# Two raw slabs kept in the output's rows until K3, rotary tables in quarters, a fifth late split slab, and a changed turn order

**Profiler page.** One profiled execution on the slowest core, in us unless ns is written; L12 is line 12 of the kernel. 1 busy time (PEld: TensorE's weight loads), 2 busy tenths in 40 slices (PEclk: granted clock), 3 DMA queues, 4 the chain that ended last, 5 costly groups with the idle time before them and its releaser, 6 DMA issues.

```text
span 585.4 us, 8621 instructions; the slowest of 8 cores (577.0 to 585.4 us)
## 1 busy us (share of the span) xinstructions
PE 558.7 (95%) x3340; PEld 510.0 (87%) x3340; DVE 430.6 (74%) x631; ACT 275.8 (47%) x392; POOL 108.6 (19%) x80
## 2 busy tenths in 40 slices
PE   7989999899999999999999999999999999999993
PEld 6889999677899989989989989989988778888873
DVE  4595683787434777775877877777369889999997
ACT  4545322576432244244244244153257667686771
POOL 2000530003333007007006007008303300100000
PEclk9999999989999999999999999999999999999998
DMA  7748784898421238239239428337139999899921
GB/s 207 213 138 257 227 175 172 259 287 249 138 74 36 100 81 282 97 93 276 92 100 278 118 75 288 97 98 262 64 118 315 282 376 319 274 331 323 290 104 72
DMA packets 32584, 111.74 MB, mean 191 GB/s; under 512 B 3888, under 2 KB 6336, under 8 KB 32160
## 3 DMA queue, kind: packets, MB, share of 16 engines
q1 hardware_dynamic: 30240, 102.32, 55.6%
q0 software_dynamic: 2304, 8.88, 5.7%
HBM read 110.13 MB, written 1.05 MB: 190 GB/s over the span
## 4 chain that ended last, share of the span: by engine, by line
PE 71%; DVE 14%; DMA 7%; issue 3%; ACT 3%; POOL 1%; SPq 0%; DVEq 0%; ACTq 0%
PE banks L639 64%; DVE slab_lo L1001 5%; PE banks L753 3%; DMA raw<-in_x_t 3%; DMA raw<-in_w_slabs 2%; PE banks L834 2%; DMA bias_row<-in_b_rows 2%; ACT slab_hi L854 1%; DVE prob_t L1007 1%; PE banks L835 1%; ACT prob_t L860 1%; DVE y_prob L1254 1%; DVE x_lo L1001 1%; ACT banks L893 1%; DVE banks L1123 0%
## 5 line engine op out<-in xcount | busy, mean ns | idle before, releaser
L854 ACT CAST slab_hi<-raw 128x1024 fp32r<-128x1024 f32 (+2 forms) x163 | 151.4, 943 | 88.6 <-PE banks L639 54.9
L1001 DVE TENSOR_TENSOR slab_lo<-raw,slab_hi 128x1024 fp32r<-128x1024 f32 (+2 forms) x131 | 136.5, 1059 | 30.5 <-ACT slab_hi L854 15.7
L639 PE MATMUL banks<-slab_hi,x_hi 128*128 128x512 f32 (+3 forms) x360 | 137.0, 381 | 4.4 <-DVE slab_lo L1001 3.3
L639 PE MATMUL banks<-slab_hi,x_lo 128*128 128x512 f32 (+3 forms) x360 | 133.3, 370 | 0.0
L639 PE MATMUL banks<-slab_lo,x_hi 128*128 128x512 f32 (+3 forms) x360 | 132.7, 369 | 0.0
L608 POOL TENSOR_TENSOR slab_lo<-raw,slab_hi 128x1024 fp32r<-128x1024 f32 x32 | 76.7, 2419 | 255.5 <-ACT slab_hi L854 255.5
L639 PE MATMUL banks<-x_hi,slab_hi 128*128 128x384 f32 (+1 forms) x512 | 120.8, 312 | 0.1
L639 PE MATMUL banks<-x_hi,slab_lo 128*128 128x384 f32 (+1 forms) x512 | 119.3, 309 | 0.0
L639 PE MATMUL banks<-x_lo,slab_hi 128*128 128x384 f32 (+1 forms) x512 | 119.2, 309 | 0.0
L639 PEld LDWEIGHTS banks<-slab_hi,x_hi 128*128 128x128 f32 x360 | 68.1, 189 | 15.8 <-DVE slab_lo L1001 4.8
L639 PEld LDWEIGHTS banks<-x_hi,slab_hi 128*128 128x128 f32 x512 | 79.9, 188 | 1.2 <-POOL slab_lo L608 0.4
(11 more groups left out here) (185 smaller groups left out, 587.5 us busy)
## 6 DMA issues: line engine op xcount, KB each, us to landing
raw<-in_w_slabs SPq DMA_DIRECT2D x132, 512.0 KB, 5.5
x_home<-in_w_slabs SPq DMA_DIRECT2D x40, 512.0 KB, 9.2
raw<-in_x_t SPq DMA_DIRECT2D x15, 512.0 KB, 5.4
bias_row<-in_b_rows POOLq DMA_DIRECT2D x13, 256.0 KB, 5.9
raw<-in_w_first SPq DMA_DIRECT2D x16, 164.0 KB, 4.7
row<-in_x_own POOLq DMA_DIRECT2D x1, 1024.0 KB, 14.9
toeplitz<-in_toep POOLq DMA_DIRECT2D x8, 128.0 KB, 4.9
kv_b<-in_ln_g POOLq DMA_DIRECT2D x1, 1024.0 KB, 12.3
```

What stands on the lines that cost most here:

```text
L639: last = nc.tensor.matmul(o, ll if p == 2 else lh, rl if p == 1 else rh, start=first and p == 0 and opens, stop=final and p == 2 and closes)
L854: last = nc.scalar.copy(h, raw_of(n)[:, at])
L1001: last = nc.vector.tensor_tensor(l, raw_of(n)[:, at], f(h), ALU.subtract)
```

**Starting point.**

| what | before |
|---|---|
| median of 3 runs | 586.5 us |
| the profiled execution's own time | 587.22 us |
| its span on the slowest core (core 5) | 585.4 us |
| spans of the 8 cores | 577.0 to 585.4 us |
| TensorE matmul busy | 558.7 us (95%) |
| VectorE, ScalarE, GpSimd busy | 430.6, 275.8, 108.6 us |
| DMA moved, mean rate | 111.74 MB, 191 GB/s |
| granted TensorE clock, by core | 0.990 to 0.995 |

**Computes.**

```python
proj = x @ w_in + b_in                              # x: 1024 x 2048, f32
qa, ka, va, ga, qb, kb, vb, gb, qi, ki, wi = split(proj)
ya = chunk_relpos_attention(qa, ka, va, rel_bias)   # 8 band heads of 128, 640 keys for 128 rows
qb, kb, qi, ki = rope(...)                          # cos and sin tables from positions
yb = indexed_sparse_attention(qb, kb, vb, qi, ki, wi, 256)  # 8 heads, top 256 keys by an indexer
y = concat([ya * silu(ga), yb * silu(gb)]) @ w_out
ple = sigmoid(x @ w_pg + b_pg) * (p @ w_ple)
out = layer_norm(ALPHA * x + y + ple, ln_g, ln_b)
```

**Patch.** Two 512 KB raw buffers more lie in `row` and serve all slabs before K3; `x_own` is loaded into `row` at K3's second step in place of K0's start, and each slab's raw buffer is now the one used longest ago. The rotary tables are made in four parts of two tiles (at steps 3, 6, 9, 12 of `first`) in place of two parts of four (at 3 and 5). From QB1 on a fifth pair of split buffers, in x's old home, joins the four, and slabs are split one further ahead. The first turn (transposition of the probabilities) of band heads 1 to 7 comes one step sooner, so that the two turns of a head are two steps apart.

```diff
@@ -107,10 +107,17 @@
 
 
 
-RAW_SLOT = [n % RAW for n in range(LATE_SLAB)]
-for _n in range(LATE_SLAB, N_SLABS):
-    _m = (_n - LATE_SLAB) % (RAW + SPARE)
-    RAW_SLOT.append((LATE_SLAB + _m) % RAW if _m < RAW else _m)
+
+ROW_SLAB = FIRST_SLAB["K3"]
+RAW_SLOT, RAW_PREVIOUS, _users = [], [], {}
+for _n in range(N_SLABS):
+    _slots = list(range(RAW)) + ([RAW, RAW + 1] if _n < ROW_SLAB else [])
+    if _n >= LATE_SLAB:
+        _slots += range(RAW + 2, RAW + 2 + SPARE)
+    _slot = min(_slots, key=lambda i: (_users.get(i, LATE_SLAB - 1 if i >= RAW + 2 else i - RAW - 2), i))
+    RAW_SLOT.append(_slot)
+    RAW_PREVIOUS.append(_users.get(_slot))
+    _users[_slot] = _n
 RAW_TURN = [RAW_SLOT[:n + 1].count(RAW_SLOT[n]) for n in range(N_SLABS)]
 
 
@@ -173,7 +180,7 @@
             stages += [(end[b], ("v_evac", n)), (spare + 2 - (n == H_A - 1), ("v_turn", n, 0)), (spare + 3 + (0 < n < H_A - 1), ("v_turn", n, 1))]
             first, late = (k1 + 4, 0) if n == 0 else (start[b] + 1, 1)
             stages += [(first, ("scores", n)), (first + 1, ("least", n)), (first + 2, ("exp", n)), (first + 3, ("norm", n)), (first + 3, ("scale", n)),
-                       (first + 4 + late, ("turn", n, 0)), (first + 5 + late, ("turn", n, 1))]
+                       (first + 4, ("turn", n, 0)), (first + 5 + late, ("turn", n, 1))]
             at = v1 + 3 if n == 0 else end[b] + 6
             stages += [(at, ("pv", n)), (at + 1, ("pv_sum", n))]
         else:
@@ -258,7 +265,7 @@
 
 
 
-PLE_AT, TABLE_AT = 2, {3: 0, 5: 1}
+PLE_AT, TABLE_AT, TABLE_TILES = 2, {3: 0, 6: 1, 9: 2, 12: 3}, 2
 
 
 def hold(eng, sem, value):
@@ -379,7 +386,7 @@
     two = lambda ap: ap.rearrange("p (a q) -> p a q", a=2)
 
     const_in, pos_in, p_in = sem("const_in"), sem("pos_in"), sem("p_in")
-    raw_in = [sem(f"raw_in{i}") for i in range(RAW + SPARE)]
+    raw_in = [sem(f"raw_in{i}") for i in range(RAW + 2 + SPARE)]
     head_in, head_ok, first_half = sem("head_in"), sem("head_ok"), sem("first_half")
     idle_set, idle_done = sem("idle_set"), sem("idle_done")
     hi_ok, lo_ok, pool_lo_ok, slab_used = sem("hi_ok"), sem("lo_ok"), sem("pool_lo_ok"), sem("slab_used")
@@ -419,11 +426,19 @@
         slot = RAW_SLOT[n]
         if slot < RAW:
             return raw[:, slot, :]
+        if slot < RAW + 2:
+            return row[:, (slot - RAW) * SLAB:(slot - RAW + 1) * SLAB]
+        slot -= 2
         at = (slot - RAW) % 2 * X_COLS + B_AT["slabs"] + (slot - RAW) // 2 * SLAB
         return x_home[:, at:at + SLAB]
 
     def slab_parts(n):
 
+        if n >= LATE_SLAB:
+            n = LATE_SLAB + (n - LATE_SLAB) % (SPLIT + 1)
+            if n == LATE_SLAB + SPLIT:
+                at = slice(OWN - SLAB, OWN)
+                return x_hi[:, at], x_lo[:, at]
         slot = (FIRST_ITEMS - 1 - n) % SPLIT
         return hi[:, slot, :], lo[:, slot, :]
 
@@ -462,8 +477,13 @@
 
             if n > FIRST_ITEMS:
                 wait_used(eng, FIRST_ITEMS - (2 if n == FIRST_ITEMS + SPLIT - 1 else 3))
+        elif n < LATE_SLAB + SPLIT:
+            wait_used(eng, n - SPLIT)
+        elif n == LATE_SLAB + SPLIT:
+
+            eng.wait_ge(proj_done, DONE_AT["V7"])
         else:
-            wait_used(eng, n - SPLIT)
+            wait_used(eng, n - SPLIT - 1)
 
     def lead(step):
 
@@ -472,7 +492,7 @@
         if step[0] == "mm" and step[3] == max(j for _, j in steps_of(step[1])):
             n = FIRST_SLAB[step[1]] + step[2]
 
-            return min(n + 1 + LEAD, N_SLABS)
+            return min(n + 1 + LEAD + (n >= LATE_SLAB), N_SLABS)
         return 0
 
     def bias_free(eng, b):
@@ -540,12 +560,10 @@
         @block.sync
         def _(sp):
             def slab(n):
-                if n >= LATE_SLAB + RAW + SPARE:
-                    wait_lo(sp, n - RAW - SPARE)
-                elif n >= LATE_SLAB + RAW:
+                if RAW_PREVIOUS[n] is not None:
+                    wait_lo(sp, RAW_PREVIOUS[n])
+                elif RAW_SLOT[n] >= RAW + 2:
                     sp.wait_ge(proj_done, DONE_AT["V7"])
-                elif n >= RAW:
-                    wait_lo(sp, n - RAW)
                 if n == 1:
 
                     sp.dma_start(raw[:, 1, 0:EARLY], io["x_t"][0][:, 0:EARLY]).then_inc(head_in, 16)
@@ -594,7 +612,6 @@
                 pool.wait_ge(hi_ok, FIRST_ITEMS)
                 pool.dma_start(mask, io["key_mask"].partition_broadcast(P)).then_inc(late_in, 16)
                 pool.dma_start(band_mask, io["key_mask"][EARLY:].partition_broadcast(P)).then_inc(late_in, 16)
-                pool.dma_start(row[:], io["x_own"]).then_inc(x_own_in, 16)
                 bias_load(BIASED[0])
                 toep_load(0)
                 toep_load(1)
@@ -620,6 +637,11 @@
                 b, s = step[1], step[2:]
                 if s == (3, 0) and b in BIASED[1:]:
                     bias_load(b)
+                if b == "K3" and s == (1, 0):
+                    for n in range(ROW_SLAB):
+                        if RAW_SLOT[n] >= RAW and RAW_SLOT[n] not in RAW_SLOT[n + 1:ROW_SLAB]:
+                            wait_lo(pool, n)
+                    pool.dma_start(row[:], io["x_own"]).then_inc(x_own_in, 16)
                 if s == (1, 0) and kind(b) == "K" and number(b) >= 2:
                     toep_load(number(b))
                 if b == "OB0" and s == (2, 0):
@@ -877,7 +899,7 @@
                     if k - 1 in TABLE_AT:
                         n = TABLE_AT[k - 1]
                         act.wait_ge(arg_ok, n + 1)
-                        at = tab[:, :, 4 * n:4 * n + 4, :]
+                        at = tab[:, :, TABLE_TILES * n:TABLE_TILES * (n + 1), :]
                         nc.scalar.activation(at, at, ACT.Sin).then_inc(tab_ok, 1)
                 elif what == "ki_turn":
 
@@ -1012,8 +1034,8 @@
                 if n == 0:
                     dve.wait_ge(pos_in, 32)
                     ch.link(nc.vector.tensor_copy(pos[:], pos_i[:]))
-                tiles = slice(4 * n, 4 * n + 4)
-                each = [P, 4, FREQS]
+                tiles = slice(TABLE_TILES * n, TABLE_TILES * (n + 1))
+                each = [P, TABLE_TILES, FREQS]
                 ch.link(nc.vector.tensor_tensor(ang[:, tiles, :], freq[:].unsqueeze(1).broadcast_to(each),
                                                 pos[:, tiles].unsqueeze(2).broadcast_to(each), ALU.mult))
                 rotary_arguments(nc, ch.link, ang[:, tiles, :], turns[:, tiles, :], tab[:, 0, tiles, :], tab[:, 1, tiles, :]).then_inc(arg_ok, 1)
```

**Predicted.** TensorE was taken to bound the kernel, 558.7 of 585.4 us busy. Gains of 2.5, 2.5 and 0.5 us, 5.5 us off 586.5, gave 581.0 us, forecast as 581.5 for possible later waits; range 578.5 to 585.5 us.

**Effect.** New time over old: 0.9948, so faster.

The changed kernel took 584.07 us (median of 5 runs, 583.3 the lowest) against 586.69 us of the kernel before in the same runs: ratio 0.9948, 95% interval 0.993 to 0.9966. It is faster by 0.5%, 2.6 us by the medians.

A forecast was written before the change was run, and what follows sets the result against it.

The forecast's parts named there:

- The start: First 45 us: TensorE 9.5 us short of full pace; table quarters and two more raw buffers give 2.5 us back.
- The indexer's blocks: TensorE idle 2.95 us in one window; two slabs loaded ahead are worth up to 3.8 us, taken as 2.5 us.
- The turns and the fifth pair together: Long stretch (TensorE lacks 1.45 of 220 us) and late stage (busy 40.00 of 40 us): together some 0.5 us gained.
- The strongest way to a slower kernel: Earlier first turn finds seven heads' probabilities not ready, 0.5 us each; with VectorE's indexer order, 590 us; chance of slower 0.06.
- The load of x's own rows: Moves into a stretch with DMA to spare (0.48) and costs nothing.

**Why the prediction came near, and where it failed.**

The kernel became 0.5% faster, 584.07 against 586.69 us, where 581.5 us had been forecast, in a range of 578.5 to 585.5 us. The main cause: two raw buffers more, tables in quarters and earlier turns brought TensorE 6.3 us ahead by the end of the band heads' long stretch (383.4 in place of 389.7 us, mean of the cores), and the lead that came with the fifth split pair, one slab more split ahead, cost much of it again. With that lead and pair alone taken out, the same kernel took 581.72 us against 588.75 us of the kernel before, ratio 0.9872 (0.9832 to 0.9912) in place of 0.9948 (0.993 to 0.9966). By the ratios 0.76% or some 4.5 us were lost to it, where the two intervals leave 0.3 to 1.2%; by the traces it is 2.5 us at the first heads of group B, right behind block V7, less 0.7 us that the pair wins at the end. Added alone to the kernel before it cost 0.5% (ratio 1.0052, 1.0023 to 1.0081).

That the time fell within the range is in part luck: the start gave less than was counted and the lead cost what was not foreseen, but the turns gave 2.2 us and took 1.1 us of it back, where 0.5 us was counted for them and the pair together. In what follows stretches are means of the eight cores, and matmuls are counted in windows of 5 us, in which some count twice.

- **The start: 2.5 us back from quarters and buffers.** Right in kind, too large. TensorE reached full pace from 30 to 45 us (104 matmuls in place of 88), but matmul 500 came only 1.3 us sooner. Part of the gain went in the first 15 us, which hold 56 to 67 matmuls on the eight cores in place of 63 to 74; on core 5 TensorE waited there once for 3.4 us, where it had waited five times for at most 1.2 us, and the granted clock was 0.90 and 0.87 in the first two windows of 15 us, where it had been 1.00. The quarters alone gave 0.8 us by matmul 500 and a ratio of 0.9966; the raw buffers alone gave nothing there: they brought the 15 us window from 15 us on to full pace, and the tables in halves took it back in the next (82 matmuls).
- **The indexer's blocks: 2.5 us, up to 3.8 us, from two slabs loaded ahead.** Right: the stretch that holds them took 63.2 in place of 66.0 us, and with the raw buffers alone 63.7 us, ratio 0.9927 (0.9894 to 0.9961). From 105 to 120 us TensorE went from 50 to 62 matmuls on the eight cores to 62 or 63 on all, at the same DMA rate on average (287 and 290 GB/s), which fits slabs loaded ahead. The clock is part of the gain, as the prediction had it: before, six of the eight cores were granted 0.94 from 105 to 135 us, after the change all had 1.00.
- **The turns and the fifth pair together: some 0.5 us gained.** This step failed, on both. The turns won 2.2 us over the long stretch. The 1.45 us that TensorE was shown idle there were five waits, 0.3 us each in the list of waits, at the transposition of V that follows the two turns of a head: VectorE had not yet read the second turn. Between the starts of the matmuls each cost some 0.5 us, since the matmul before it still counted as busy. With the first turn a step sooner these waits are gone. They then lost 1.1 us at V7, where head 7's turn follows QB0's on one bank; with the earlier turns alone the ratio was 0.9979 (0.9954 to 1.0004), and the long stretch took 243.5 in place of 246.0 us. The fifth pair gained 0.7 us at the very end (the last 189 matmuls in 35.2 us in place of 35.9), and its lead lost 2.5 us at the first heads of group B, 23.0 us against 20.5 us without it.
- **The strongest way to a slower kernel: the earlier turns find no probabilities.** The wrong rival. No turn waited for them in the changed kernel. The danger was in the lead, for which the prediction named no price: it looked at a window, 520 to 560 us, in which TensorE was 40.00 of 40 us busy, and that lies behind the place where the lead does harm.
- **The load of x's own rows costs nothing at K3.** Nothing in the trace speaks against it; no run isolated it.

How the lead harms: ScalarE and VectorE each run the splits and the attention's steps in one fixed order. A greater lead puts each slab's split one step sooner in that order. From QB1's sixth slab on, the raw buffers lie in x's old home, whose loads can only be issued once V7 is done. A sooner split brings no sooner slab; it puts three of these slabs, not two, ahead of head 8's softmax in VectorE's order. Where the third was split only 9.2 to 10.4 us after the issue of the loads (four cores), the softmax began after 11.4 to 12.6 us in place of 9.4 to 9.6 us, and TensorE waited 4.3 to 4.6 us for the probabilities; where it was split after 6.7 to 7.3 us (the other four), the softmax began after 9.0 to 9.5 us and the wait was 1.9 to 3.1 us. The mean wait was 3.4 us, against 1.9 us with four pairs. On core 5 it then ran at a granted clock of 0.50 for 6.8 us, at 1.2 in place of 2.4 GHz, so that the wait was paid for again; all eight cores had such a fall, and none in the kernel before. The Trainium skill, page "TensorE: Matmul & The Clock Gate", Part 1, says that the gate sets the array's rate by how busy TensorE has been of late, at half or full; the 0.50 behind the wait agrees with that. That the lead and not the pair is at fault is shown by a kernel with all five pairs whose greater lead began 16 slabs later: ratio 0.9893 (0.9873 to 0.9913), with 20.4 us for the first heads of group B.

Open: why the third slab lands some 3 us later on half of the cores. And 1.3 us of the loss at the first heads of group B stay when the lead is taken out (20.5 us against 19.2). Most of them are three cores whose clock fell there (21.7 to 22.3 us); the other five took 19.3 to 20.1 us. The two raw buffers alone, which bring TensorE there early, had 19.6 us, the earlier turns alone, which do not, 20.0 us, each with two cores whose clock fell. What makes it fall on one core and not on another with the same wait is not shown.

**What to carry to other kernels.**

A lead is not only a count of buffers: on an engine that works in one fixed order, splitting ahead of what can have landed blocks the work behind it. Before the lead is made greater, count how many splits of slabs that cannot have landed yet come ahead of the next step that TensorE needs. Look for its harm at the place where a new set of buffers is first filled, not in the steady window behind it. And a stretch in which TensorE is all but fully busy by the records can still give back more than its idle time: compare the numbers of matmuls in equal windows, and look in the list of waits for a short one that comes back.

**What the runs showed of the hardware.**

The cost of one wait was not its length alone. In the changed kernel TensorE stood from about 448 to 452 us, and the granted clock was 0.60, 0.50, 0.50 and 0.70 in the four windows of 2 us behind it; it was back at 1.00 from 460 to 462 us. The cores with waits of 4.3 us or more show 0.66 to 0.83 from 450 to 460 us; those with waits of 1.9 to 3.1 us show 0.83 to 0.97, part of their fall being earlier. With four pairs and waits of 2.4 us at most in all, five cores kept 1.00 and three had 0.83, at a wait of 2.0 us each, which one of the five had too. In the kernel before, with 1.3 to 1.8 us, the clock stayed at 1.00 on all eight cores there; with the fifth pair added to it, one core with a wait of 1.6 us fell to 0.83.

What half the clock does to a matmul shows at the start of core 5: behind the wait of 3.4 us products of 320 columns started 0.27 us apart, where they start 0.15 us apart at 1.00.
